# Conditioning products in whole parts of 1024 columns, and norm sums in a bank of their own

### Which function is being tuned?

```python
def adaln(cvec, w, b):
    m = jax.nn.silu(cvec) @ w + b          # w is 1024 x 6144, for each layer
    return jnp.split(m[:, None, :], 6, axis=-1)

for l in range(DEPTH):
    sh1, sc1, g1, sh2, sc2, g2 = adaln(cvec, ada_w[l], ada_b[l])
    h = rmsnorm(x, norm1_g[l]) * (1 + sc1) + sh1
    # even layer: projection, convolution and attention, projection
    # odd layer: Fourier mixing and a projection
    x = x + g1 * mix
    h = rmsnorm(x, norm2_g[l]) * (1 + sc2) + sh2
    # even layer: dense SwiGLU; odd layer: router, top 2 of 8 expert SwiGLU
    x = x + g2 * ff
```

### What does the change do?

A unit becomes a part: one whole vector of 1024 columns, in four pieces of 256 rows and 1024 columns, with 256 columns a product. Parts stand where pairs of units stood; the second part of layer 0's tail moves whole to the second norm, and the last part of layer 1 whole to the fourth norm, so that none is left behind the router. Norm sums go to spare columns of bank 7 with a semaphore of their own and take no rotating bank. In attention a part follows every fourth step.

```diff
-FFN_ADA = {0: ((0, 11),), 1: ((1, 0),), 2: ((1, 1),), 3: ((1, 2), (1, 3))}
+FFN_ADA = {1: ((1, 0),), 3: ((1, 1),)}
+ADA_PIECES = 4
+ADA_COLS = D // STRIPS
...
-        def ada_products(l, u, between=None):
+        def ada_products(l, hooks=None):
 
             b = bank()
-            for part in range(2):
-                w = ada_weights(l, part, signals[0] + 1)
-                for k in range(4):
-                    last = ada_block(b, w, part, k)
-                if part == 0:
+            for q in range(ADA_PIECES):
+                if hooks and q in hooks:
+                    hooks[q]()
+                if q < ADA_PIECES - 1:
+                    wholes[0] += 1
+                    w = whole_weights(f"ada{l}", (whole_used, wholes[0]))
+                else:
+                    w = whole_weights(f"ada{l}", (mm_done, signals[0] + 1))
+                for k in range(2):
+                    for j in range(STRIPS):
+                        last = mm(b[STRIP * j:STRIP * (j + 1), 0:ADA_COLS], cond[:, 2 * q + k, :],
+                                  w[:, k, j * ADA_COLS:(j + 1) * ADA_COLS], q == 0 and k == 0, q == ADA_PIECES - 1 and k == 1)
+                if q < ADA_PIECES - 1:
                     last.then_inc(whole_used, 1)
-                    if between:
-                        between()
             done(last)
...
         def norm_sum(k):
-            b = bank()
...
-                        last = mm(b[rows, g:g + 1], hT[:, c, g * P + STRIP * j:g * P + STRIP * (j + 1)], ones[:, 0:1],
+                        last = mm(ps[STRIP * j:STRIP * (j + 1), 7, T + g:T + g + 1],
+                                  hT[:, c, g * P + STRIP * j:g * P + STRIP * (j + 1)], ones[:, 0:1],
                                   c == ADDED and g == 0, c == KT - 1, skip_group_check=True)
...
-            done(last)
-            norm_turn.append(turn[0])
+            last.then_inc(sum_full, 1)
+            norm_reach.append(reach())
...
-        ada_products(0, 0)
+        ada_products(0)
         norm_sum(0)
-        ada_products(0, 1, lambda: norm_rows(0))
-        ada_products(0, 2)
-        first = next_split("win")
-        near[0] = 1
-        ada_products(0, 3)
+        first = []
+        def take_first():
+            first.extend(next_split("win"))
+            near[0] = 1
+        ada_products(0, {1: lambda: norm_rows(0), 2: take_first})
...
         for _u in range(3):
-            project("win", h_r, attention_step, half_hook=attention_ada)
+            project("win", h_r, attention_step)
+            ada_products(0)
...
         norm_sum(1)
-        ada_products(0, 10, lambda: norm_rows(1))
+        ada_products(0, {2: lambda: norm_rows(1)})
...
-        ada_products(1, 4)
-        pe.wait_ge(ffn_added, KT)
-        norm_sum(2)
-        ada_products(1, 5, lambda: norm_rows(2))
+        def ffn_norm_sum():
+            pe.wait_ge(ffn_added, KT)
+            norm_sum(2)
+        ada_products(1, {2: ffn_norm_sum, 3: lambda: norm_rows(2)})
...
-        ada_products(1, 6)
+        ada_products(1)
         pe.wait_ge(evac_done, dftn_written)
...
-        ada_products(1, 7)
-        ada_products(1, 8)
+        ada_products(1)
         pe.wait_ge(evac_done, f_written)
         at_turn["wf"] = turn[0]
         project("wf", f_r)
-        ada_products(1, 9)
         at_turn["wf_1"] = turn[0]
         project("wf", f_r)
         norm_sum(3)
-        ada_products(1, 10, lambda: norm_rows(3))
+        ada_products(1, {2: lambda: norm_rows(3)})
...
         h_chunks(3, route)
-        ada_products(1, 11)
         pe.wait_ge(chosen_ready, 1)
```

More of the change, by code:

```diff
@@ L96, in by_cols, with ada @@
         plan.append((name, slice(0, D), slice(c, c + n)))
[L98 to L101, removed]
+    def ada(l, part, pieces=range(ADA_PIECES)):
+        for q in pieces:
+            whole.add(len(plan))
+            plan.append((f"ada{l}", slice(q * D // ADA_PIECES, (q + 1) * D // ADA_PIECES), slice(part * D, (part + 1) * D)))
     def project(name, u):
@@ L109, in down @@
             plan.append(("w2", slice(r, r + COLS // 2), slice(0, D)))
-    ada(0, (0, 1, 2))
+    ada(0, 0)
+    ada(0, 1, (0, 1))
     by_cols("win", 3 * COLS)
-    ada(0, (3,))
+    ada(0, 1, (2, 3))
     by_cols("win", 3 * COLS + COLS // 2)
@@ L117, in dense_plan @@
     for n, u in enumerate((1, 2, 0)):
-        for half in range(2):
-            by_cols("win", u * COLS + half * COLS // 2)
-            ada(0, (4 + 2 * n + half,))
+        project("win", u)
+        ada(0, 2 + n)
     for u in range(2):
         project("wout", u)
-    ada(0, (10,))
+    ada(0, 5)
     for s in range(FFN_SLICES):
@@ L127, in dense_plan @@
             by_cols("w3", c)
-            for l, u in FFN_ADA.get(2 * s + b, ()):
-                ada(l, (u,))
+            for l, part in FFN_ADA.get(2 * s + b, ()):
+                ada(l, part)
         if s:
@@ L132, in dense_plan @@
     down(FFN_SLICES - 1)
-    ada(1, (4, 5))
-    ada(1, (6, 7, 8))
+    ada(1, 2)
+    ada(1, 3)
+    ada(1, 4)
     project("wf", 0)
-    ada(1, (9,))
     project("wf", 1)
-    ada(1, (10,))
-    ada(1, (11,))
+    ada(1, 5)
     return plan, whole
@@ L172 @@
 assert MOE_PIECES % PAIR == 0 and len(MOE_PLAN) == MOE_PIECES
-ROWS = 4
+ROWS = 2
 ADDED = KT - 3
@@ L200, in _build @@
     cond = sb("cond", [P, KT, STRIP])
-    ada_rows = sb("ada_rows", [P, ROWS, P])
+    ada_rows = sb("ada_rows", [P, ROWS, ADA_COLS])
     mods = sb("mods", [P, 2, 48, NG])
@@ L341, in _build @@
     sq_done, sq_added = sem("sq_done"), sem("sq_added")
+    sum_full, mean_ready = sem("sum_full"), sem("mean_ready")
     std_ready = sem("std_ready")
@@ L414, in _build @@
     up_half = []
-    norm_turn = []
+    norm_reach = []
     signal_of_turn = {}
@@ L421, in turn_half_of @@
         return turn_half[signal_of_turn[n]]
-    def norm_half(k):
-        return turn_half_of(norm_turn[k] - 1)
     def ffn_cols(s):
@@ L516, in transposes, with project @@
             done(last)
-        def ada_weights(l, part, signal):
-            if part == 0:
[L521 to L529, removed]
-        def ada_products(l, u, between=None):
-            b = bank()
-            for part in range(2):
-                w = ada_weights(l, part, signals[0] + 1)
-                for k in range(4):
-                    last = ada_block(b, w, part, k)
-                if part == 0:
+        def ada_products(l, hooks=None):
+            b = bank()
+            for q in range(ADA_PIECES):
[11 more added lines that the diff above has]
+                if q < ADA_PIECES - 1:
                     last.then_inc(whole_used, 1)
-                    if between:
-                        between()
             done(last)
-        def project(name, src, chunk_hook=None, by_chunk=None, half_hook=None):
+        def project(name, src, chunk_hook=None, by_chunk=None):
             for part in range(2):
@@ L570, in project @@
                         chunk_hook()
-                if half_hook:
-                    half_hook()
         def norm_sum(k):
-            b = bank()
             for c in range(ADDED, KT):
@@ L583, in norm_sum @@
                     for j in range(STRIPS):
-                        rows = slice(STRIP * j, STRIP * (j + 1))
-                        last = mm(b[rows, g:g + 1], hT[:, c, g * P + STRIP * j:g * P + STRIP * (j + 1)], ones[:, 0:1],
+                        last = mm(ps[STRIP * j:STRIP * (j + 1), 7, T + g:T + g + 1],
+                                  hT[:, c, g * P + STRIP * j:g * P + STRIP * (j + 1)], ones[:, 0:1],
                                   c == ADDED and g == 0, c == KT - 1, skip_group_check=True)
@@ L764, in up @@
                 ups[0] += 2
-                for unit in FFN_ADA.get(2 * s + pair, ()):
-                    ada_products(*unit)
+                for l, _part in FFN_ADA.get(2 * s + pair, ()):
+                    ada_products(l)
         def down(s):
@@ L913, in side_rows @@
                 pe.wait_ge(hg_odd, KT // 2)
-                pe.wait_ge(mods_done, 2 * 12)
+                pe.wait_ge(mods_done, 2 * 6)
             elif n > 1:
@@ L1141, in norm @@
             split_ahead(used)
-            act.wait_ge(evac_done, norm_turn[k])
+            act.wait_ge(mean_ready, k + 1)
             act.activation(var[:], var[:], ACT.Sqrt).then_inc(std_ready, 1)
@@ L1194, in ffn_chunk @@
             return c + 1
-        norm(1, evac_done, wout_chunk, norm_half(1))
+        norm(1, evac_done, wout_chunk, norm_reach[1])
         act.wait_ge(out_kv, 32)
@@ L1203, in _ @@
             act.activation(ffn_silu[:, a % 2, :], ps[:, 4 + a % 4, 0:T], ACT.Silu).then_inc(silu_done, 1)
-        norm(2, ffn_added, ffn_chunk, norm_half(2))
+        norm(2, ffn_added, ffn_chunk, norm_reach[2])
         h_tokens(tok)
-        norm(3, evac_done, wf_chunk, norm_half(3))
+        norm(3, evac_done, wf_chunk, norm_reach[3])
         split_ahead(N_SPLIT)
@@ L1350, in ada_rows_out, with ada_mods @@
                 dve.wait_ge(mods_done, len(rows_turn) - ROWS + 1)
```

(44 more changed lines are left out.)

### What does the profiler show before the change?

One profiled execution on the slowest core, in us unless ns is written; L12 is line 12 of the kernel. 1 busy time (PEld: TensorE's weight loads), 2 busy tenths in 40 slices (PEclk: granted clock), 3 DMA queues, 4 the chain that ended last, 5 costly groups with the idle time before them and its releaser, 6 DMA issues.

```text
span 1314.2 us, 39817 instructions
## 1 busy us (share of the span) xinstructions
PE 1224.8 (93%) x18864; PEld 884.2 (67%) x18864; DVE 355.1 (27%) x641; ACT 228.9 (17%) x307; POOL 33.3 (3%) x53
## 2 busy tenths in 40 slices
PE   5999999999989899999999999997779999999775
PEld 4899899999979766655556666664445666665343
DVE  3758664555365421101100000010001010001032
ACT  2434353333232310011000001000000000000001
POOL 1200100000010000000000000000000000000100
PEclk8899999999999799999999999999999999999899
DMA  9957778655465879999999999999999999999993
GB/s 378 370 208 279 272 297 332 259 187 193 161 253 229 335 297 412 405 412 427 424 425 426 425 425 424 426 424 427 425 427 424 425 425 417 412 414 419 424 426 157
DMA packets 44147, 470.70 MB, mean 358 GB/s; under 512 B 5140, under 2 KB 7736, under 8 KB 9544
## 3 DMA queue, kind: packets, MB, share of 16 engines
q1 hardware_dynamic: 42248, 462.85, 85.9%
q0 software_dynamic: 1392, 4.89, 1.0%
q10 hardware_dynamic: 336, 0.34, 0.1%
HBM read 463.99 MB, written 4.06 MB: 356 GB/s over the span
## 4 chain that ended last, share of the span: by engine, by line
PE 80%; DMA 16%; DVE 2%; issue 1%; ACT 0%; POOL 0%; ACTq 0%; SPq 0%; DVEq 0%; POOLq 0%
PE ps L502 79%; DMA raw<-moe_stream 14%; DMA raw<-dense_stream 2%; PE ps L515 0%; PE ps L605 0%; DMA hT<-in_final_g 0%; DVE hT L1394 0%; POOL hT L1069 0%; PE ps L682 0%; DVE tok L1834 0%; PE ps L921 0%; DVE w_lo L1306 0%; DVE hT L1398 0%; ACT w_hi L1123 0%; DVE ada_rows L1351 0%
## 5 line engine op out<-in xcount | busy, mean ns | idle before, releaser
L502 PE MATMUL ps<-raw,hg 128*32 128x256 f32 x9408 | 521.7, 381 | 26.0 <-DMA raw<-moe_stream 26.0
L502 PEld LDWEIGHTS ps<-raw,hg 128*32 128x32 f32 x9408 | 306.8, 110 | 233.4 <-DMA raw<-moe_stream 22.4
L502 PE MATMUL ps<-rnd,w_hi 128*128 128x256 f32 x1632 | 298.9, 286 | 5.5 <-DVE rnd L1406 4.2
L502 PE MATMUL ps<-raw,arena 128*32 128x256 f32 x4704 | 265.0, 384 | 21.6 <-DMA raw<-moe_stream 21.6
L502 PEld LDWEIGHTS ps<-rnd,w_hi 128*128 128x128 f32 x1632 | 255.6, 193 | 9.7 <-issue 7.5
L502 PEld LDWEIGHTS ps<-raw,arena 128*32 128x32 f32 x4704 | 155.8, 111 | 126.8 <-issue 19.8
L502 PE MATMUL ps<-rnd,w_lo 128*128 128x256 f32 x816 | 231.6, 284 | 0.0
L1761 DVE TENSOR_TENSOR arena<-ps,arena 64x768 f32<-64x768 f32 (+1 forms) x48 | 41.3, 860 | 643.9 <-ACT arena L1229 643.8
L502 PEld LDWEIGHTS ps<-rnd,w_lo 128*128 128x128 f32 x816 | 157.4, 193 | 0.0
L1306 DVE TENSOR_TENSOR w_lo<-raw,w_hi 128x2048 fp32r<-128x2048 f32 x53 | 121.2, 2291 | 111.0 <-ACT w_hi L1123 111.0
L1229 ACT ACTIVATE arena<-ps 64x768 f32<-64x768 f32 (+1 forms) x56 | 40.4, 722 | 631.7 <-PE ps L502 631.7
(11 more groups left out here) (176 smaller groups left out, 419.7 us busy)
## 6 DMA issues: line engine op xcount, KB each, us to landing
raw<-moe_stream SPq DMA_DIRECT2D x168, 2048.0 KB, 22.2
raw<-dense_stream SPq DMA_DIRECT2D x101, 1024.0 KB, 8.2
y_rows<-arena SPq DMA_DIRECT2D x20, 96.0 KB, 14.0
out<-tok SPq DMA_DIRECT2D x2, 512.0 KB, 3.2
arena<-dft_constants POOLq DMA_DIRECT2D x1, 640.0 KB, 9.6
tok<-in_x_prompt SPq DMA_DIRECT2D x1, 512.0 KB, 4.5
tok<-in_x_sample SPq DMA_DIRECT2D x1, 512.0 KB, 5.3
arena<-bias_table POOLq DMA_DIRECT2D x1, 512.0 KB, 12.8
```

The source lines that it names most:

```text
L502: return pe.matmul(out, lhsT, rhs, start=first, stop=last, **kw)
```

### How fast was the old version?

| | |
|---|---|
| time, median of 3 runs | 1316.89 us (1315.14 to 1318.36) |
| profiled execution, span | 1314.2 us |
| TensorE (PE) busy | 1224.8 us, 93% |
| VectorE / ScalarE busy | 355.1 us / 228.9 us |
| chain that ended last | PE 80%, DMA 16%, DVE 2% |
| TensorE idle for moe_stream | 26.0 us and 21.6 us, in the two groups of expert products |
| conditioning products | 1536 instructions, 53.4 us busy |
| PE busy in 50:100, 250:300, 400:450 us | 50.00, 50.00, 47.49 of 50 |

### Did it help?

Change in run time: +0.85%.

The changed kernel took 1328.51 us (median; 1328.16 to 1329.07), the kernel before beside it 1316.51 us (1315.14 to 1318.36): a ratio of 1.0085 with a 95% interval of 1.0071 to 1.0099, so 11 to 12 us slower. The profiled executions differ by a little more, 1327.2 us against 1314.2 us.

A forecast was written before the change was run, and what follows sets the result against it. TensorE was taken to bound the kernel up to about 450 us, then the streaming of expert weights. Terms -2.4 - 3.0 + 1.3 - 1.1 + 0.6 + 1.5 = -3.1 us gave 1313.8 us, between 1309.5 and 1317.0.

The forecast's parts named there:

- Two units cost 3.70 us, a part 3.46 us, so 0.24 us are saved a part: Conditioning products: two 128-column units take 3.70 us, one 256-column part 3.46; twelve save about 0.24 each, 2.4 on the path.
- The beginning waits for the same nine loads; 0.3 us more for the wide transpose: Start of the kernel: same nine loads awaited; each 256-column transpose costs 0.3 us more, twice, +0.6 us in the sum.
- Attention pays 1.5 us of new waits: Attention: a part after every fourth step, instead of a unit after every second, adds 1.5 us of waits.
- At the second norm 1.9 us are gained and 0.8 lost: Second norm: one more unit fills TensorE's wait for rounded activations, gaining 1.9 us, less 0.8 for later row products.
- Nothing changes in the Fourier stage but the price of the products: Fourier stage: no term of its own in the sum, only the general saving of about 0.24 us a part.
- At the fourth norm +1.3 us, behind the router -3.0 us: Fourth norm: the moved unit costs about 1.3 us; behind the router, without it, ranking products start 3.0 us earlier.
- An earlier start of the experts moves the end by as much: Experts: their ring of weight buffers is full when the first starts, so an earlier start moves the end equally.
- The strongest way that I named to a slower kernel: Attention: VectorE can't follow the denser steps, TensorE loses 1 us at each of eight heads, 8 us in all, 1320.3 us.

### Why was the prediction wrong?

I forecast 1313.8 us between 1309.5 and 1317.0 and faster; measured were 1328.51 us.

**Main cause.** The change put two more conditioning pieces ahead of the first feed-forward piece (four for two) and of the first Fourier projection piece (twelve for ten). All come through the same seven buffers, so these weights, which must be split, arrived late, and VectorE, which splits weights ahead in its program before it clears the next TensorE result, held back finished results. With VectorE's split of one Fourier piece put off, and nothing else changed, the kernel took 1320.90 us: by the ratio to the kernel before, 7.8 of the 11 to 12 us were this one wait. With the part at the second norm moved away as well it took 1318.11 us, within 0.15% of the kernel before. With the old products in the new places it took 1334.22 us and showed the same two waits, so the products' form was not the cause. For the second norm the waiting of results behind a split is read from the trace alone: to move the part took its loads and its products away together, and that alone gave about 2.9 us, not clear of the noise.

The Trainium skill states, on the page "PSUM — Partial Sum Buffer" in the section "Engine vs sequencer instructions", that the queues of ScalarE, VectorE and GpSimdE are strict first in, first out. The trace agrees: the transpose of a finished part stood until 406.50 us behind a split whose weight landed at 402.3 us, and came at 397.64 us with the split behind it.

Step by step:

- *Two units cost 3.70 us, a part 3.46 us, so 0.24 us are saved a part.* The sizes were off, and the difference came out in part by luck. A part took 3.66 us at full clock, not 3.46. Two units that stand apart took 1.95 us each, so 0.24 us are saved against these, but two units in a row took 3.70, and against these only 0.04. That half the instructions do not halve the time was right.
- *The beginning waits for the same nine loads; 0.3 us more for the wide transpose.* Right in the sum, by luck in the cause: the first projection came 0.3 us later, but the wide transpose gave only 0.13 of it (0.46 us instead of 0.33); the products behind the last conditioning load began 0.14 us later (31.42 us instead of 31.28).
- *Attention pays 1.5 us of new waits.* Nearly right: from the first to the last step attention took 63.0 us instead of 62.4 (73.20 to 136.19, against 72.80 to 135.24), though its three parts save 0.7. TensorE waited for VectorE, as feared, but only twice (0.95 us at 89.92 and 0.40 us at 113.52), not at each head.
- *At the second norm 1.9 us are gained and 0.8 lost.* Wrong; this is one of the two steps that failed. I counted TensorE's gap and forgot that the work that fills it comes through the same seven buffers as the weights behind it. Two more conditioning pieces now lay in front of the first feed-forward weights. ScalarE waited 4.3 us for these, the residual waited behind the split, and TensorE stood still for 3.6 us. Its clock then fell to half (granted 0.71 from 162 to 166 us and 0.50 from 166 to 170), so that half a part, which the rows of the norm now wait for, took 3.62 us instead of 1.93. The first feed-forward product came 8.2 us later, and 2.8 of this came back in the stage, which had four units' worth of conditioning to do instead of five.
- *Nothing changes in the Fourier stage but the price of the products.* The other step that failed, left out of the sum altogether. The chain gives its size: +8.8 us between the position DFT and the last residual. The channel DFT took 21.3 instead of 14.0 us: TensorE waited 4.1 us in it for VectorE, and the 40 instructions behind the wait took 11.8 us, at a granted clock of 0.50 from 407 to 412 us, where at full clock they would take 8.8 (estimated from 64 in 14.08 us). The rest adds 1.5 us: 2.1 more for the position DFT (at a granted clock of 0.50 until 388 us, where it had been 1.00), 1.7 for a whole part in place of a unit, and 2.3 less behind it, mostly as no unit stands between the projections.
- *At the fourth norm +1.3 us, behind the router -3.0 us.* The mechanism was right, the second size only partly paid out. From the last residual to the first router product it took 5.3 instead of 4.1 us, so +1.2. From the token transposes to the gathering it took 5.8 instead of 8.0 us, so -2.2, as the ranking products ran at half clock (1.95 us). In the kernel with the split put off and the part moved they took 1.03 us in the chain, and the gain was 3.1 us.
- *An earlier start of the experts moves the end by as much.* Right, with the other sign: the gathering was 12.4 us late and the end 13.0.

The strongest way that I named to a slower kernel, VectorE unable to follow attention, is not what happened; attention lost 0.6 us of the 13.

About the clock the page "TensorE: Matmul & The Clock Gate" of the Trainium skill says, in "Part 1: The HAM clock gate", that TensorE's clock gate is throttled by default and that activity releases it. The trace agrees: the two falls above, to a granted 0.50, follow TensorE's idle times of 3.6 us at the second norm and of some 0.2 to 1.2 us apiece before the position DFT, and both times the clock came back to 1.00 while TensorE worked. The kernel before had such a fall at the third norm too, but earlier: after a wait of 2.45 us it was granted 0.50 from 372 to 374 us and 1.00 again for the position DFT.

With the split put off and the part moved, the kernel is still only level with the one before, though the router gives 3.1 us. The feed-forward stage takes 203.0 us from its first product to its first residual, against 199.5. It holds three parts where five units stood, 1.2 us more by 3.66 and 1.95 us apiece, and with nothing to fill the second norm TensorE came into it after a wait of 2.46 us, granted 0.50 up to 170 us where it had 1.00.

What stays open: whether pieces four in a row, or only the places of the parts in the load order, make the loads late was not tried apart. Why the old units in the new places stop for 2.58 us at the router was not tried.

### What carries over to other kernels?

A unit of work that fills a gap of one engine also occupies buffers from its load until its use. Before such units are joined or moved, write down for each load behind them which use frees its buffer, and compare that with the time at which it is wanted. And where an engine both prepares data ahead and clears results, look at which of the two stands first in its program: putting off one early preparation by a few results, an edit of four lines, was worth 7.8 us here, while halving the number of the conditioning instructions was worth 0.04 to 0.24 us a part.

### What did the runs show of the hardware that I had not expected?

A gap is paid twice. After TensorE had waited 3.6 us at the second norm, 32 conditioning instructions took 3.62 us, where 32 of the same shape took 1.93 at full clock at the fourth norm. TensorE's timeline of the changed kernel:

```profile
164.77 0.91 PE L501 MATMUL ps<-cst,hT 128*32 128x1 f32 x32 [3.62 <-ACT hT L1123]
165.52 3.62 PE L501 MATMUL ps<-raw,cond 128*32 128x256 f32 x32
...
446.91 1.93 PE L501 MATMUL ps<-raw,cond 128*32 128x256 f32 x32
```

After the many short waits of the third norm, the position DFT took 9.27 us instead of 7.14. The other way round it shows too. With the part taken out of the second norm, TensorE waited 2.5 us there and was granted 0.50 at the start of the feed-forward stage, where the kernel before, with a whole unit at that norm and 1.6 us of waiting left, kept 1.00.
